# Weight sums of the next MLP step in another place of VectorE's queue, and other blocks for two low parts, in a float32 encoder kernel

## The edit

1. VectorE, down half: the sums for the next step are no longer made in halves between additions. S1 and S2 are made whole (1024 columns) behind the additions of the fourth down product, S4 whole behind add_down(0, 5), and S3 at the start of the next up_half, before add_up(0).
2. The low parts of A11 and A12 in steps 1 to 7 go to two blocks that hold u at other times (lo_late_A11 at SPARE_AT, over u's S2 and part of S3; lo_late_A12 in the A12 block of u and part of S4's). A11 stays raw until S3 is summed. GpSimd cuts them in cut_late, which also waits for the down units that read those blocks of u: those of T3 for A11, all of them for A12.
3. The high part of B22 uses slot 3 instead of 2, so it waits for B11's product and not for T3's; S1's high part then waits for B22's product instead of B11's.
4. SP loads A11 and A21 of the next step after product 4 (S3), A12 after product 5, A22 after product 6.
5. Step 0: add_up(2) and (3) come before the T sums of the weights; the first parts of the high cuts of T2 and T1 on ScalarE (hi_t) come before the last two turns.

```diff
-W_HI_SLOT = [0, 1, 2, 3, 0, 1, 2, 3, 0, 1, 2, 0, 1, 2]
-W_SUMS = [(w, h) for w in ("S1", "S2", "S3", "S4") for h in range(2)] + [(w, 1) for w in ("T1", "T2", "T3", "T4")]
+W_HI_SLOT = [0, 1, 2, 3, 0, 1, 2, 3, 0, 1, 2, 0, 1, 3]
+W_SUMS = ["S1", "S2", "S4", "S3", "T1", "T2", "T3", "T4"]
...
-    steps += [("turn2", 4, 0), ("norm2_late", 5), ("turn2", 4, 1), ("up", 0), ("turn2", 5, 0), ("turn2", 5, 1), ("up", 1)]
+    steps += [("turn2", 4, 0), ("norm2_late", 5), ("turn2", 4, 1), ("up", 0), ("hi_t", "T2"), ("turn2", 5, 0),
+              ("hi_t", "T1"), ("turn2", 5, 1), ("up", 1)]
...
+        w_lo_late = [placed(SPARE_AT, "lo_late_A11", [P, 1024], F32R)]
...
+        w_lo_late.append(placed(XN_AT + U_BLOCK, "lo_late_A12", [P, 1024], F32R))
...
-                for name in ("A11", "A12", "A21", "A22"):
-                    sp.wait_ge(up_done, i * UP_COUNT + (2 * (W_HOMES.index(name) + 1) - UP_COUNT))
+                for name, last in (("A11", "S3"), ("A21", "S3"), ("A12", "S4"), ("A22", "A22")):
+                    sp.wait_ge(up_done, i * UP_COUNT + (2 * (W_NAMES.index(last) + 1) - UP_COUNT))
                     load_w(i, name)
...
+            def cut_late(i, m):
+
+                home = W_HOMES[m]
+                pool.wait_ge(w_cut, i * W_COUNT + m + 1)
+                pool.wait_ge(down_done, i * DOWN_COUNT + ((down_end(U_S3), DOWN_COUNT)[m] - DOWN_COUNT))
+                pool.tensor_tensor(w_lo_late[m][:, :], w_raw[home][:, :], w_hi[W_HI_SLOT[m]][:, :].bitcast(F32),
+                                   ALU.subtract).then_inc(w_ready, 1)
...
-                if m in (0, 1):
-                    wait_summed(pool, i, ("S3", "S4")[m])
+                if m in (0, 1, 2):
+                    wait_summed(pool, i, ("S3", "S4", "S4")[m])
...
-                cut_w(i, 0)
-                cut_w(i, 1)
+                cut_late(i, 0)
+                cut_late(i, 1)
...
-                    whi, wlo = w_view(w_hi[hi], n), w_view(w_lo[home], n)
+                    whi, wlo = w_view(w_hi[hi], n), w_view(w_lo[home] if first or n > 1 else w_lo_late[n], n)
...
             def up_half(i, first=False):
 
+                if not first:
+                    sum_w(i, "S3")
                 add_up(i, 0)
                 add_up(i, 1)
                 if first:
                     cut_t("T3", 5)
                     cut_t("B22", 6)
-                for name in ("T1", "T2"):
+                    add_up(i, 2)
+                    add_up(i, 3)
+                for name in ("T1", "T2", "T3", "T4"):
                     sum_w(i, name)
-                for name in ("T3", "T4"):
-                    sum_w(i, name)
-                for v in range(2, 6):
-                    add_up(i, v)
+                if not first:
+                    add_up(i, 2)
+                    add_up(i, 3)
+                add_up(i, 4)
+                add_up(i, 5)
...
-                add_down(i, 0, 1)
-                sum_next("S1", 0)
-                add_down(i, 1, 1)
-                sum_next("S1", 1)
-                add_down(i, 2, 1)
-                add_down(i, 0, 2)
-                sum_next("S2", 0)
-                add_down(i, 1, 2)
-                sum_next("S2", 1)
-                add_down(i, 2, 2)
+                for r in range(3):
+                    add_down(i, r, 1)
+                for r in range(3):
+                    add_down(i, r, 2)
                 cut_u(i, U_A12)
...
+                for r in range(3):
+                    add_down(i, r, 3)
+                if more:
+                    sum_w(i + 1, "S1")
+                    sum_w(i + 1, "S2")
+                for r in range(3):
+                    add_down(i, r, 4)
...
                 for r, n in tail:
                     add_down(i, r, n)
+                    if (r, n) == (0, 5):
+                        sum_w(i + 1, "S4")
```

More of the change, by code:

```diff
@@ L780, in wait_used, with wait_summed @@
                 eng.wait_ge(down_done, i * DOWN_COUNT + down_end(m - 7))
-        def wait_summed(eng, i, name, half=1):
-            eng.wait_ge(w_summed, i * len(W_SUMS) + (W_SUMS.index((name, half)) + 1))
+        def wait_summed(eng, i, name):
+            eng.wait_ge(w_summed, i * len(W_SUMS) + (W_SUMS.index(name) + 1))
         def wait_squared(eng, i, at, c):
@@ L1552, in _ @@
                     cut_w(0, s[1])
+                elif kind == "hi_t":
+                    cut_t(s[1], slice(0, 2 * P), {"T1": 5, "T2": 6}[s[1]])
                 elif kind == "load_gain":
@@ L1562, in _ @@
             keep(0, 0, 0)
-            cut_t("T2", slice(0, 2 * P), 6)
+            cut_t("T2", slice(2 * P, HALF), 10)
             keep(0, 0, 1)
-            cut_t("T1", slice(0, 2 * P), 5)
-            cut_t("T2", slice(2 * P, HALF), 10)
             cut_t("T1", slice(2 * P, HALF), 9)
@@ L1732, in rotate_b, with sum_w @@
                                   ALU.add).then_inc(unit_free[n % 2], 1)
-            def sum_w(i, name, half=None):
-                cols = slice(0, 1024) if half is None else slice(half * 512, (half + 1) * 512)
-                w = {n: tensor[:, cols] for n, tensor in w_raw.items()}
+            def sum_w(i, name):
+                w = {n: tensor[:, :] for n, tensor in w_raw.items()}
                 if name == "S1":
@@ L1743, in sum_w @@
                     wait_landed(dve, i, "A11")
-                    wait_summed(dve, i, "S1", half)
+                    wait_summed(dve, i, "S1")
                     out = dve.tensor_tensor(w["S2"], w["S1"], w["A11"], ALU.subtract)
@@ L1749, in sum_w @@
                     wait_landed(dve, i, "A12")
-                    wait_summed(dve, i, "S2", half)
+                    wait_summed(dve, i, "S2")
                     out = dve.tensor_tensor(w["S4"], w["A12"], w["S2"], ALU.subtract)
@@ L1847, in down_half @@
             def down_half(i, more=True):
-                def sum_next(name, half):
-                    if more:
-                        sum_w(i + 1, name, half)
                 for r in range(3):
@@ L1855, in down_half @@
                 cut_u(i, U_S3)
-                add_down(i, 0, 1)
-                sum_next("S1", 0)
-                add_down(i, 1, 1)
-                sum_next("S1", 1)
-                add_down(i, 2, 1)
-                add_down(i, 0, 2)
-                sum_next("S2", 0)
-                add_down(i, 1, 2)
-                sum_next("S2", 1)
-                add_down(i, 2, 2)
-                cut_u(i, U_A12)
-                add_down(i, 0, 3)
-                sum_next("S3", 0)
-                add_down(i, 1, 3)
-                sum_next("S3", 1)
-                add_down(i, 2, 3)
-                add_down(i, 0, 4)
-                sum_next("S4", 0)
-                add_down(i, 1, 4)
-                sum_next("S4", 1)
-                add_down(i, 2, 4)
+                for r in range(3):
+                    add_down(i, r, 1)
+                for r in range(3):
+                    add_down(i, r, 2)
+                cut_u(i, U_A12)
+                for r in range(3):
[5 more added lines that the diff above has]
+                    add_down(i, r, 4)
             def maxima(u):
@@ L1980, in _ @@
                 elif kind == "sum_up":
-                    for name in ("S1", "S2", "S3", "S4"):
-                        for half in range(2):
-                            sum_w(0, name, half)
+                    for name in ("S1", "S2", "S4", "S3"):
+                        sum_w(0, name)
                 elif kind == "norm2_late":
@@ L2134, in _ @@
                 add_down(0, r, n)
+                if (r, n) == (0, 5):
+                    sum_w(1, "S4")
             with dve.Fori(1, MLP_STEPS - 1) as i:
```

## What the kernel has to compute

```
x = x + mixed @ w_out
h = rmsnorm(x, g_mlp)
u = jnp.square(jax.nn.relu(h @ w_up))     # w_up 1024 x 4096
return x + u @ w_down                     # w_down 4096 x 1024
```

## The kernel as it stood

| | |
|---|---|
| median of 3 runs | 1134.59 us (1134.12 to 1135.85) |
| the profiled execution | 1133.48 us, its span 1131.7 us |
| TensorE busy | 1072.4 us, 95% of the span |
| VectorE busy | 679.5 us, 60% |
| ScalarE busy | 527.2 us, 47% |
| GpSimd busy | 500.8 us, 44% |
| mean granted clock of TensorE | 0.994 |

### Its profile

How to read it: one execution, slowest core, us unless ns; L and a number is a source line. 1 busy time by engine, 2 the same in 40 slices (tenths; PEclk the granted TensorE clock), 3 DMA queues, 4 the chain that set the end, 5 groups by cost and what they waited for, 6 DMA issues and landing times.

```text
span 1131.7 us, 16583 instructions
## 1 busy us (share of the span) xinstructions
PE 1072.4 (95%) x5946; PEld 944.5 (83%) x5946; DVE 679.5 (60%) x1080; ACT 527.2 (47%) x1008; POOL 500.8 (44%) x259
## 2 busy tenths in 40 slices
PE   7999999999999999999997799899998989899997
PEld 6877788888889999999786779798796969798895
DVE  6466544645544245216336895867678595967676
ACT  6526555645654213123144544546362635446364
POOL 5412011120202405036322967666665766566663
PEclk9999999999999999999999899999999999999999
DMA  9520110202020302113503012121221212121102
GB/s 306 167 65 11 39 37 1 76 1 75 1 76 3 114 1 94 44 50 102 196 19 112 20 56 75 57 93 56 74 72 40 74 56 79 51 93 56 56 19 111
DMA packets 53494, 77.10 MB, mean 68 GB/s; under 512 B 5696, under 2 KB 32704, under 8 KB 53440
## 3 DMA queue, kind: packets, MB, share of 16 engines
q1 hardware_dynamic: 51216, 72.61, 20.0%
q10 hardware_dynamic: 2224, 3.77, 0.9%
HBM read 73.17 MB, written 3.19 MB: 67 GB/s over the span
## 4 chain that ended last, share of the span: by engine, by line
PE 86%; DVE 8%; issue 3%; ACT 2%; DMA 0%; DVEq 0%; SPq 0%; ACTq 0%
PE unit_ps L956 13%; PE unit_ps L958 11%; PE unit_ps L957 11%; PE score_ps L1127 4%; PE score_ps L1126 3%; PE score_ps L1124 3%; PE out_ps L1100 3%; PE turn_ps L1076 3%; DVE raw_S L1745 2%; PE turn_ps L1157 2%; PE out_ps L1157 2%; PE unit_ps L1127 2%; PE unit_ps L1124 2%; PE unit_ps L1126 2%; PE out_ps L1158 2%
## 5 line engine op out<-in xcount | busy, mean ns | idle before, releaser
L880 POOL TENSOR_TENSOR ring_lo<-ring_whole,ring_hi 128x512 fp32r<-128x512 f32 x108 | 143.1, 1347 | 365.8 <-ACT ring_hi L1258 365.5
L956 PE MATMUL unit_ps<-ring_hi,act_hi 128*128 128x512 f32 x336 | 144.1, 429 | 1.4 <-DVE act_lo L2122 1.4
L957 PE MATMUL unit_ps<-ring_lo,act_hi 128*128 128x512 f32 x336 | 132.1, 393 | 0.0
L958 PE MATMUL unit_ps<-ring_hi,act_lo 128*128 128x512 f32 x336 | 132.0, 393 | 0.0
L903 POOL TENSOR_TENSOR lo_A<-raw_A,w_hi 128x1024 fp32r<-128x1024 f32 x32 | 80.5, 2517 | 81.4 <-ACT w_hi L1267 68.8
L903 POOL TENSOR_TENSOR lo_B<-raw_B,w_hi 128x1024 fp32r<-128x1024 f32 x32 | 81.0, 2533 | 67.2 <-ACT w_hi L1267 59.2
L956 PEld LDWEIGHTS unit_ps<-ring_hi,act_hi 128*128 128x128 f32 x336 | 75.2, 224 | 16.6 <-issue 7.0
L956 PE MATMUL unit_ps<-act_hi,ring_hi 128*128 128x384 f32 x256 | 87.0, 340 | 0.2 <-DVE mix_part L2054 0.2
L958 PE MATMUL unit_ps<-act_hi,ring_lo 128*128 128x384 f32 x256 | 85.7, 335 | 0.0
L957 PE MATMUL unit_ps<-act_lo,ring_hi 128*128 128x384 f32 x256 | 85.6, 334 | 0.0
L958 PEld LDWEIGHTS unit_ps<-ring_hi,act_lo 128*128 128x128 f32 x336 | 75.2, 224 | 9.7
(11 more groups left out here) (297 smaller groups left out, 2956.7 us busy)
## 6 DMA issues: line engine op xcount, KB each, us to landing
raw_A<-in_w_up SPq DMA_DIRECT2D x32, 512.0 KB, 3.8
raw_B<-in_w_down SPq DMA_DIRECT2D x32, 512.0 KB, 3.3
ring_whole<-in_w_in SPq DMA_DIRECT2D x48, 256.0 KB, 4.5
ring_whole<-in_w_in SPq DMA_DIRECT2D x64, 128.0 KB, 3.0
ring_whole<-in_w_out SPq DMA_DIRECT2D x16, 256.0 KB, 4.1
xT<-in_x_turned SPq DMA_DIRECT2D x16, 192.0 KB, 4.1
x_in<-in_x_prompt SPq DMA_DIRECT2D x4, 512.0 KB, 7.5
ring_whole<-in_w_a_out SPq DMA_DIRECT2D x16, 128.0 KB, 2.9
```

The source lines that it names most:

```text
L880: pool.tensor_tensor(ring_lo[:, slot, :], ring_whole[:, slot, :], ring_hi[:, slot, :].bitcast(F32), ALU.subtract).then_inc(lo_cut, 1)
L956: pe.matmul(out, sta[0], mov[0], start=first, stop=False)
L957: pe.matmul(out, sta[0], mov[1], start=False, stop=False)
L958: return pe.matmul(out, sta[1], mov[0], start=False, stop=last)
```

## On the chip

The kernel now needs 3.3% less time.

| | before | changed |
|---|---|---|
| median of the runs | 1134.51 us (1134.12 to 1135.85) | 1097.68 us (1097.33 to 1098.13, 4 runs) |
| ratio, 95% interval | | 0.9674 [0.9657, 0.969] |
| span of the profiled execution | 1131.7 us | 1096.3 us |

The account below looks back on a forecast made before the run. TensorE was taken to wait for VectorE's additions, held up by sums taking turns with GpSimd's cuts. 28.2 + 2.9 + 4.4 = 35.5 us off 1133.48 gives 1098.0, median 1.1 higher: 1099 us; range 1093 to 1112.

Parts of the forecast that it names:

- Down half: 6 x 4.70 us: Down halves of steps 1 to 6: fourth product's waits on additions go, 4.70 us each, 28.2 us together.
- What is late next: End of the down half: S1 ends at 19.0 us, S2 at 22.3, later additions in time, cost 0.
- The up half's race: Up half: T4's sum gets its turn 0.2 us before B11's low cut, so the S4 product does not wait, cost 0.
- Step 0: 2.9 + 4.4 = 7.3 us: Step 0: 2.9 us from its down half's waits and restarts, 4.4 us from its front with the A22 addition ahead.
- the early high parts: Step 0: high parts of T2 and T1 start GpSimd sooner, but its cut holds up VectorE's T4 addition; 0.8 us taken.
- B: Up half: T4's sum loses its turn to B11's cut, 1.7 us in each of seven, 1111 us; chance 0.14.
- C: Down half: its sums are late for the last units, up to 3.6 us a step, 1112 to 1124 us; chance 0.11.
- D: Up half: VectorE loses two more turns between S3 and T4, S4 product stands 5.9 us, 1140 us, slower; chance 0.05.

Follow-up runs that it names:

- the first experiment: The kernel before with the S sums made whole instead of in halves, left in their old places: 1102.78 us, 0.9723.
- the added turn: The changed kernel with one more 1024-column sum ahead of T1's sum in the up halves of steps 1 to 7: 1117.36 us, 0.9853.
- the last experiment: The kernel before with whole sums in old places, early high parts and step 0's T sums parted; no new blocks, slot, loads or places: 1097.34 us, 0.968.
- a better order in step 0: The changed kernel with step 0's T sums parted: S1 piece's additions after T2, T4's sum after the first six u sums: 1095.7 us, 0.9661.

## Review

### Why the prediction was right

- **Down half: 6 x 4.70 us.** Measured 28.2 us, to the last digit, since the last step's 29.0 us was the length without a wait. Its reason was half of the matter. The prediction put the gain on the place ("each addition can follow its unit at once") and gave nothing to the sums being whole. The table of four above shows that whole sums left where they were do as well. What cost 4.7 us was both at once: eight requests that could each meet a GpSimd operation, two of which asked 0.09 and 0.07 us behind the start of one, and additions with waiting units behind them. The halves' own time is not it: two of 0.68 us take 0.15 us more than one whole sum of 1.21. A whole sum can meet a cut just as badly (3.43 us); in the old places S1, S2 and S3 did not, and the expectation had worked that out for S1 and S2 from times. That the number came out to the digit does not bear out the reason given.
- **What is late next.** S1 at 19.0 and S2 at 22.3 were forecast, 19.0 and 22.35 measured. The cost of 0 held; e.g. S4 met no cut and ended at 792.38. The experiment with S3 behind S4 shows how little room is left: one sum more there costs 0.57 us a step.
- **The up half's race.** S3's, S4's and A22's cuts were forecast to end at 10.7, 14.1 and 17.4 us, T3's sum at 18.5, T4's at 19.6; measured 10.8, 14.2, 17.5, 18.6, 19.7. The lead over B11's cut was 0.2 us on paper and 0.14 in the trace. It was no luck of one step: it is 0.13 to 0.15 us in all seven steps of that trace, and 0.13 to 0.16 in the six other traces of experiments with this up half. The times agree, since a lost turn would cost 1.7 us or more in each of seven steps, and all four runs lie within 0.8 us.
- **Step 0: 2.9 + 4.4 = 7.3 us.** Measured 7.15. The 2.9 is 3.07 (the first experiment's down half), so 4.1 remain for 4.4. The T sums ended at 646.9 (646.4), u's S1 low part at 653.5 (653.2), and TensorE went on at 653.61 (653.3). Step 0 began 0.42 us later in the changed kernel's trace (608.16 against 607.74), so within the step 7.57 us were gained. The order inside the chain was not the forecast one: T1 and T2 ended at 637.4 and 640.8 instead of 639.2 and 640.3. In the second trace of the changed kernel a cut asked first, T1 took 3.29 us instead of 1.57, and T4 still ended 39.0 us after the step's first matmul where it ended 38.7 in the first. The term least well sized is the early high parts, 0.8 taken, 2.1 in the medians, 1.0 in the traces.
- **The rivals.** B, C and D did not come. The price of a late T4 is real, as the added turn shows: 2.4 us a step for a whole turn, where B, which loses less, was put at 1.7. D's loss of two turns was not made in any run. In every chain read the two engines alternated when both had asked, which D would have had otherwise. C named the right place: behind S4 the sum S3 does not fit without TensorE waiting.
- **The parts of the change that do little for the time:** the slot gives nothing (1098.17 against 1097.68 and 1097.89). The new places, the two new blocks and the new load order give nothing in steps 1 to 7, where the last experiment has down and up halves of 29.00 and 29.48 us without them. Its 1097.34 us owe something to a better order in step 0; the kernel with that order and all the parts is 1.6 us faster.

The rows agree with the rule of the Trainium skill (SBUF — State Buffer, "SBUF: two separate sides"), that the pair of ports is held for a whole instruction: wherever a sum and a cut met in the rows above, one ended after the other, a whole sum 1.07 to 1.1 us behind the cut and half a sum 0.54 or 0.55. Who goes next when both wait is shown by the rows alone.

### What to carry to other kernels

Where VectorE's sums of two SBUF operands run at the same time as GpSimd's operations, count requests and not only busy time. Each request may cost the rest of the other engine's operation (2.86 us instead of 0.68 here). So make such sums whole, or place them where nobody waits for what is queued behind them, and look at which moment each asks. Write the alternation down as a chain with times from the trace; here eight turns came out within 0.1 us, which is enough to say who is first. A removed wait is not a gain of its size: the step-0 order took away 7.24 us of waiting and gave 2.0 us alone, because other pieces were late right behind it. A right total does not show the reason either; the single edits did, and they did most of it with fewer changes, so test edits both alone and on top of each other.

### What was not expected of the hardware

The granted clock of TensorE falls from 1.00 to its lower level (0.50 over 603 to 606 us in the first trace of the changed kernel) at different places in executions whose work up to there is the same. Windows of the changed kernel in its two traces show it best, first the one read above, then the other (us, busy times, then clock, DMA share, GB/s):

```profile
601.00:607.00 6.00, 5.07 (x19) 4.08 (x20) 3.99 (x7) 1.19 (x2) 0.00 (x0) 0.72 0.01 3
...
607.00:650.00 43.00, 35.72 (x199) 33.24 (x197) 30.35 (x27) 25.87 (x41) 31.34 (x11) 1.00 0.31 98
```

```profile
600.00:607.00 7.00, 4.69 (x28) 3.79 (x28) 6.03 (x10) 1.20 (x2) 0.00 (x0) 1.00 0.01 2
607.00:650.00 43.00, 37.30 (x192) 35.16 (x190) 30.27 (x28) 26.68 (x43) 30.82 (x12) 0.92 0.31 98
```

And of the kernel before:

```profile
600.00:607.00 7.00, 4.66 (x25) 3.48 (x24) 6.17 (x9) 1.67 (x4) 0.00 (x0) 1.00 0.00 0
...
636.00:643.00 7.00, 0.53 (x4) 0.21 (x2) 7.00 (x2) 0.00 (x0) 7.00 (x3) 0.78 0.25 76
```

In the first window TensorE had waited twice, 1.76 and 0.57 us (within 0.02), in all three traces. The first trace of the changed kernel fell there and ran at 1.00 from 607 us on; the second ran there at 1.00 and fell later, as did the kernel before, which fell from 622 on, behind its 3.58 us wait. Of the experiments, those of the halves in the new places, the step-0 order alone, S1 and S2 back, and u's A11 on VectorE fell early (0.76, 0.76, 0.76, 0.83 over 600 to 607 us); the other eight did not (1.00). The two traces of the one kernel differ by 0.3 us in step 0 (70.35 and 70.68) and by 0.7 in the span (1096.3 and 1095.6), so differences below 1 us between single profiles say little; the small effects above are given by medians first. Why it falls at one place in one execution and at another in the next stays open.
